# First norm from the loaded columns, two heads multiplied in quarters, an fp32 pooling product and a new order in the front of a decoder layer on eight cores

## The diff under test

The five row tiles of x and their loads go. ScalarE squares each 1 MB unit of `x_cols` after it has landed, GpSimd (units 0 and 1) and VectorE (units 2 and 3) add the squares up to one tile of 128 x 512, and TensorE sums that over the partitions with a matmul against ones; mean, root and reciprocal are then computed on 128 x 512 values. Heads 0 and 1 are multiplied together, a quarter of each with each unit of x, and their weights are loaded in quarters between the units of x, the first of which comes in four parts. Ten small matmuls stand ahead. The pooling product is one fp32 matmul per tile on the unsplit weights, where there were three on the split ones. `lru_last` and `conv_last` leave in one store. The gate weights (`w_rg`) are loaded ahead of unit 5, the identity ahead of unit 10, and the places of the units and of each head's work in the order are new.

```diff
+WARM = 10
+BY_POOL = 2
+SPREAD_AT = (2, 2)
 X_UNITS = KC // X_PER
-ROW_TILES = [(r, min(P, HALO_AT - r)) for r in range(0, HALO_AT, P)] + [(HALO_AT, GROWS)]
...
-STREAM = [("ux", 0), ("ux", 1), ("ux", 2), ("po", 0), ("po", 1), ("ux", 3), ("po", 2), ("po", 3), ("ux", 4),
-          ("po", 4), ("po", 5), ("ux", 5), ("po", 6), ("po", 7), ("ux", 6), ("ga", 0), ("ga", 1), ("ga", 2),
-          ("ux", 7), ("ga", 3), ("ga", 4), ("ga", 5), ("ga", 6), ("wp", 0), ("ga", 7)]
+STREAM = [("ux", 0), ("ux", 1), ("ux", 2), ("po", 0), ("po", 1), ("po", 2), ("ux", 3), ("po", 3), ("po", 4), ("ux", 4),
+          ("po", 5), ("po", 6), ("ux", 5), ("po", 7), ("ga", 0), ("ux", 6), ("ga", 1), ("ga", 2), ("ux", 7),
+          ("ga", 3), ("ga", 4), ("ga", 5), ("wp", 0), ("ga", 6), ("ga", 7)]
 STREAM += [("out", k) for k in (*range(HEADS, KC), *range(HEADS))]
 STREAM += [("up", b * KC + k) for b in range(BLOCKS) for k in range(KC)]
 STREAM += [("down", k) for k in range(FK)]
 INDEX = {key: w for w, key in enumerate(STREAM)}
-GATE_AT = [INDEX[key] for key in (("po", 1), ("po", 2), ("po", 4), ("po", 6), ("ga", 0), ("ga", 2), ("ga", 3), ("ga", 7))]
+GATE_AT = [(6, 1), (7, 0), (8, 0), (9, 3), (12, 2), (15, 2), (19, 0), (22, 0)]
 UX_BANK = [0, 1, 5, 0, 1, 0, 1, 0]
+WHOLE = [INDEX["wp", 0]]
 W_PARTS = 4
-FIRST_ROWS = 3
-LOADS = ([("w", 0)] + [("x", r) for r in range(X_UNITS)] + [("w", 1)] + [("row", t) for t in range(FIRST_ROWS)] + [("w", 2)]
-         + [("row", t) for t in range(FIRST_ROWS, len(ROW_TILES))] + [("w", w) for w in range(3, len(STREAM))])
+TOGETHER = 2
+LOADS = [("x", r) for r in range(X_UNITS)] + [("w", w) for w in range(len(STREAM))]
 LOAD_OF = {key: r for r, key in enumerate(LOADS)}
+PARTED = [LOAD_OF[key] for key in (("x", 0), ("w", 0), ("w", 1))]
 GA_END, PO_END, OUT_END = INDEX["ga", GK - 1], INDEX["po", GK - 1], INDEX["out", HEADS - 1]
 UP_END = [INDEX["up", (b + 1) * KC - 1] for b in range(BLOCKS)]
 LAST = len(STREAM) - 1
...
 SLOT = {w: w % SLOTS for w in range(len(STREAM))}
-ROWS_AFTER = {t: 1 if t < FIRST_ROWS else 2 for t in range(len(ROW_TILES))}
-NORM_AFTER = 2
+MEANS_AFTER, NORM_AFTER = 3, 4
 UX = [INDEX["ux", m] for m in range(HEADS)]
-EVAC_AFTER = [NORM_AFTER + 1, NORM_AFTER + 2] + [u + 3 for u in UX[2:]]
...
+EVAC_AFTER = [4, 6, 6, 10, 12, 15, 18, 20]
+GATES_AFTER = [8, 9, 11, 11, 14, 17, 21, 24]
+DECAY_AFTER = [8, 9, 11, 11, 14, 17, 21, 24]
+ROOT_AFTER = [8, 9, 11, 12, 14, 17, 21, 24]
+SCAN_AFTER = [8, 9, 11, 12, 15, 18, 21, 24]
+POOL_ROWS_AFTER = 20
+TURN_POOL_AT = 20
+POOLED_AFTER = 21
+Y_POOL_AFTER = 24
+GATE_ROWS_AFTER = 27
+TURN_GATE_AT = 26
+GELU_AFTER = 29
+Y_LRU_AFTER = 32
+X2_AFTER = 41
+R2_AFTER = 47
...
-        after = place("pooled_hi", [P, HEADS, T], F32R, x_lo_at)
-        after = place("pooled_lo", [P, HEADS, T], F32R, after)
+        after = place("pooled", [P, HEADS, T], F32, x_lo_at)
...
-        place("diagonals", [P, COLS], F32, at[0] - 4 * COLS)
+        place("squares", [P, X_PER, COLS], F32, lru_at)
+        place("square_sums", [P, COLS], F32, lru_at + 4 * X_PER * COLS)
+        place("more_squares", [P, X_PER, COLS], F32, 4 * UNIT * (RAW + SLOTS - 1))
...
+        def halves(w):
+            return TOGETHER * (W_PARTS - 1) + w + 1 - sum(whole <= w for whole in WHOLE)
         def high_done(w, part=W_PARTS - 1):
-            return hi_ready, w + part + 1
+            return hi_ready, (TOGETHER * part + w + 1 if w < TOGETHER else halves(w))
         def low_done(w, part=W_PARTS - 1):
-            return lo_ready, w + part + 1
+            return lo_ready, (TOGETHER * part + w + 1 if w < TOGETHER else halves(w))
         def used(w):
...
-            return raw_in[r % RAW], 16 * (r // RAW + (r % RAW > 0))
+            return raw_in[r % RAW], 16 * (r // RAW + (r % RAW not in PARTED))
...
             sp.dma_start(vec[:], d["vec"]).then_inc(vec_in, 16)
-            for c in range(W_PARTS):
-                sp.dma_start(bank_part(raw_of(0), c), bank_part(d["w_ux"][0], c)).then_inc(first_in[c], 16)
+            def load_part(w, c):
+                sp.dma_start(bank_part(raw_of(w), c), bank_part(d["w_ux"][w], c)).then_inc(first_in[w][c], 16)
+            load_part(0, 0)
+            for i in range(X_PER):
+                sp.dma_start(bank_part(raw_slot(LOAD_OF["x", 0]), i), bank_part(d["x_cols"][0], i)).then_inc(first_x_in[i], 16)
+            load_part(1, 0)
+            for c in range(1, W_PARTS):
+                load_part(0, c)
                 load(LOAD_OF["x", c])
-            for r in range(LOAD_OF["w", 1], RAW):
-                load(r)
-            sp.dma_start(ident[:], d["ident"]).then_inc(ident_in, 16)
-            for r in range(RAW, len(LOADS)):
-                if LOADS[r] == ("w", 4):
+                load_part(1, c)
+            for r in range(LOAD_OF["w", TOGETHER], len(LOADS)):
+                if LOADS[r] == ("w", 5):
                     sp.dma_start(w_rg[:], d["w_rg"]).then_inc(gates_in, 16)
+                if LOADS[r] == ("w", 10):
+                    sp.dma_start(ident[:], d["ident"]).then_inc(ident_in, 16)
                 load(r)
...
+            half = X_PER // 2
+            for r in range(BY_POOL):
+                squares = squares_of[r]
+                pool.wait_ge(x_squared, r + 1)
+                pool.tensor_tensor(squares[:, 0:half, :], squares[:, 0:half, :], squares[:, half:X_PER, :],
+                                   ALU.add).then_inc(squares_folded, 1)
+                pool.wait_ge(squares_folded, r + 1)
+                if r == 0:
+                    pool.tensor_tensor(square_sums[:], squares[:, 0, :], squares[:, 1, :], ALU.add).then_inc(squares_summed, 1)
+                else:
+                    pool.tensor_tensor(squares[:, 0, :], squares[:, 0, :], squares[:, 1, :], ALU.add).then_inc(squares_folded, 1)
+                    pool.wait_ge(squares_folded, r + 2)
+                    pool.wait_ge(squares_summed, r)
+                    pool.tensor_tensor(square_sums[:], square_sums[:], squares[:, 0, :], ALU.add).then_inc(squares_summed, 1)
...
-            pool.wait_ge(lru_done, HEADS)
-            pool.dma_start(d["lru_last"], h_own[:, :, T - SAMPLES:T]).then_inc(stored, 16)
-            pool.dma_start(d["conv_last"], conv_last[:]).then_inc(stored, 16)
+            pool.wait_ge(lasts_ready, 1)
+            pool.dma_start(d["lasts"], lasts[:]).then_inc(stored, 16)
...
             def lru_input(w, m, ks):
                 wh, wl = (v.rearrange("p (k e) -> p k e", k=KC) for v in split_of(w))
-                if w > 0:
-                    pe.wait_ge(*high_done(w))
-                    pe.wait_ge(*low_done(w))
+                part = ks.start // X_PER if w < TOGETHER else W_PARTS - 1
+                pe.wait_ge(*high_done(w, part))
+                pe.wait_ge(*low_done(w, part))
                 if ks.start == 0 and UX_BANK[m] in UX_BANK[0:m]:
                     pe.wait_ge(ext_ready, m - UX_BANK[0:m][::-1].index(UX_BANK[m]))
                 for k in range(KC)[ks]:
                     if m == 0:
-                        pe.wait_ge(*high_done(w, k // X_PER))
-                        pe.wait_ge(*low_done(w, k // X_PER))
                         pe.wait_ge(x_hi_ready, k + 1)
                         pe.wait_ge(x_lo_ready, k + 1)
                     for t, (a, x) in enumerate(((wh, x_hi), (wh, x_lo), (wl, x_hi))):
...
             def spread_norm():
                 pe.wait_ge(ones_set, 1)
-                pe.wait_ge(diagonals_ready, len(ROW_TILES))
-                for first, rows in ROW_TILES:
-                    mm = pe.matmul(ps[:, 4, first:first + rows], ones[0:rows, :], diagonals[0:rows, first:first + rows],
-                                   start=True, stop=True)
-                mm.then_inc(spread, 1)
+                pe.wait_ge(squares_summed, X_UNITS)
+                pe.matmul(ps[0:GROWS, 3, 0:1], square_sums[:, HALO_AT:COLS], ones[:, 0:1], start=True, stop=True)
+                pe.matmul(ps[:, 4, :], ones[:], square_sums[:], start=True, stop=True).then_inc(spread, 1)
+            def warm_up():
+                pe.wait_ge(ones_set, 1)
+                for _ in range(WARM):
+                    pe.matmul(ps[:, 7, 0:P], ones[:], ones[:], start=True, stop=True)
             def turn_gate():
...
             def pool_product(w):
-                pe.wait_ge(*high_done(w))
-                pe.wait_ge(*low_done(w))
-                pe.wait_ge(pooled_lo_ready, 1)
+                pe.wait_ge(*landed(LOAD_OF["w", w]))
+                pe.wait_ge(pooled_ready, 1)
+                whole = raw_of(w).rearrange("p (k e) -> p k e", k=HEADS)
                 for m in range(HEADS):
                     out = ps[:, 6 + m // 4, m % 4 * T:(m % 4 + 1) * T]
                     cols = slice(m % 2 * P, (m % 2 + 1) * P)
                     for i in range(2):
                         k = m // 2 * 2 + i
-                        whk, wlk = (v.rearrange("p (k e) -> p k e", k=HEADS)[:, k, cols] for v in split_of(w))
```

(149 more changed lines are left out.)

70 lines of the change are left out of this document (20 added, 50 removed).

## The program it belongs to

```python
def rmsnorm(x, g):
    return x * lax.rsqrt(jnp.mean(x * x, axis=-1, keepdims=True) + EPS) * g

def layer(x, ...):                       # D_MODEL 2048, W_LRU 1024, D_FF 8192
    proj = rmsnorm(x, norm_mix_g) @ w_in
    u_x, u_gate, u_pool = split(proj)    # 1024 columns each
    xc, new_conv = causal_conv(u_x, conv_buf, conv_w, conv_b)          # width 4
    hs, h_last = rg_lru(xc, lru_h0, pos, w_a, b_a, w_x, b_x, lam)      # 8 heads of 128, scan over time
    y_lru = hs * gelu(u_gate)
    y_pool, new_pool = pool_mix(u_pool, pool_buf, pos, w_pool, scale)  # windows 2, 4, 8, 16
    x = x + concat([y_lru, y_pool]) @ w_out
    f = relu(rmsnorm(x, norm_mlp_g) @ w_up)
    return x + (f * f) @ w_down, h_last, new_conv, new_pool
# then y = rmsnorm(x, norm_final_g); 512 prompt rows and 8 samples, all float32
```

## Baseline

| | before |
|---|---|
| median of 3 runs | 651.05 us (649.34 to 651.45) |
| the profiled execution | 649.2 us, span of its slowest core 647.4 us |
| PE, PEld busy | 600.6 us (93%), 376.0 us (58%) |
| DVE, ACT, POOL busy | 493.6 us (76%), 430.4 us (66%), 38.6 us (6%) |
| DMA | 189.43 MB, mean 293 GB/s |

### One profiled run, no edit

How to read it: one execution, slowest core, us unless ns; L and a number is a source line. 1 busy time by engine, 2 the same in 40 slices (tenths; PEclk the granted TensorE clock), 3 DMA queues, 4 the chain that set the end, 5 groups by cost and what they waited for, 6 DMA issues and landing times.

```text
span 647.4 us, 6416 instructions; the slowest of 8 cores (639.9 to 647.4 us)
## 1 busy us (share of the span) xinstructions
PE 600.6 (93%) x2506; PEld 376.0 (58%) x2506; DVE 493.6 (76%) x443; ACT 430.4 (66%) x350; POOL 38.6 (6%) x41
## 2 busy tenths in 40 slices
PE   1879999999799998999999999999999999999991
PEld 1657777767576555656665655656665544454550
DVE  2736898888778878776977987987987777777774
ACT  3755767777777756766667778768765665655662
POOL 1000000000111000002001204004000000000003
PEclk9999999999768887888889999999999999999996
DMA  8999976655549899999999999999999999999971
GB/s 257 334 243 345 341 247 195 196 170 173 186 148 224 218 313 348 348 348 354 324 344 346 343 350 339 333 332 342 340 340 337 345 337 340 339 340 338 344 229 34
DMA packets 29741, 189.43 MB, mean 293 GB/s; under 512 B 3295, under 2 KB 3599, under 8 KB 9096
## 3 DMA queue, kind: packets, MB, share of 16 engines
q1 hardware_dynamic: 29136, 187.43, 88.5%
q0 software_dynamic: 576, 1.60, 1.0%
HBM read 188.24 MB, written 0.78 MB: 292 GB/s over the span
## 4 chain that ended last, share of the span: by engine, by line
PE 64%; DMA 20%; DVE 5%; ACT 5%; issue 2%; SPq 1%; ACTq 0%; DVEq 0%
DMA raw<-w_down 16%; PE ps L451 16%; PE ps L448 15%; PE ps L446 15%; PE ps L497 9%; DMA raw<-w_ux 5%; PE ps L472 3%; ACT w_hi L633 3%; DVE raw_lo L811 2%; PE ps L509 2%; PE ps L478 2%; PE ps L567 1%; PE ps L534 1%; SPq L360 1%; SPq L377 0%
## 5 line engine op out<-in xcount | busy, mean ns | idle before, releaser
L811 DVE TENSOR_TENSOR raw_lo<-raw,w_hi 128x2048 fp32r<-128x2048 f32 x167 | 383.6, 2309 | 112.9 <-ACT w_hi L633 112.7
L633 ACT ACTIVATE w_hi<-raw 128x2048 fp32r<-128x2048 f32 x167 | 318.2, 1916 | 154.3 <-PE ps L451 70.3
L451 PE MATMUL ps<-raw_lo,f_hi 128*68 128x512 f32 x252 | 70.0, 399 | 5.0 <-DVE raw_lo L811 4.6
L448 PE MATMUL ps<-w_hi,x_lo 128*68 128x512 f32 x256 | 73.8, 413 | 0.0
L451 PE MATMUL ps<-raw_lo,x_hi 128*68 128x512 f32 x256 | 73.6, 412 | 0.0
L446 PE MATMUL ps<-w_hi,x_hi 128*68 128x512 f32 x256 | 73.4, 411 | 0.0
L497 PE MATMUL ps<-x_hi,w_hi 128*128 128x512 f32 x128 | 52.2, 408 | 20.9 <-DVE x_lo L1030 13.7
L446 PE MATMUL ps<-w_hi,f_hi 128*68 128x512 f32 x252 | 69.1, 396 | 0.7 <-ACT w_hi L633 0.6
L448 PE MATMUL ps<-w_hi,f_lo 128*68 128x512 f32 x252 | 68.4, 393 | 0.0
L451 PEld LDWEIGHTS ps<-raw_lo,f_hi 128*68 128x68 f32 x252 | 32.3, 138 | 36.4 <-DVE raw_lo L811 19.1
L451 PEld LDWEIGHTS ps<-raw_lo,x_hi 128*68 128x68 f32 x256 | 37.7, 147 | 25.4 <-issue 0.8
(11 more groups left out here) (167 smaller groups left out, 494.3 us busy)
## 6 DMA issues: line engine op xcount, KB each, us to landing
raw<-w_up SPq DMA_DIRECT2D x64, 1024.0 KB, 10.5
raw<-w_down SPq DMA_DIRECT2D x63, 1024.0 KB, 24.8
raw<-w_in SPq DMA_DIRECT2D x16, 1024.0 KB, 13.5
raw<-w_out SPq DMA_DIRECT2D x16, 1024.0 KB, 7.1
raw<-w_ux SPq DMA_DIRECT2D x7, 1024.0 KB, 19.6
raw<-x_cols SPq DMA_DIRECT2D x4, 1024.0 KB, 12.3
raw<-x_rows SPq DMA_DIRECT2D x3, 1024.0 KB, 22.6
raw<-w_ux SPq DMA_DIRECT2D x4, 256.0 KB, 10.6
```

The lines of the kernel that those rows point to most:

```text
L448: pe.matmul(ps[0:rows, bank + c, :], low, wh[:, c * BANK:(c + 1) * BANK], start=False, stop=False)
L451: mm = pe.matmul(ps[0:rows, bank + c, :], high, wl[:, c * BANK:(c + 1) * BANK], start=False, stop=last)
L633: act.activation(split_of(w)[0], raw_of(w), ACT.Copy).then_inc(hi_ready, 1)
L811: dve.tensor_tensor(low, raw_of(w), high.bitcast(F32), ALU.subtract).then_inc(lo_ready, 1)
```

## Measured

New time over old: 0.983, so faster.

The changed kernel takes 639.45 us (median of 4 runs, 637.41 to 639.95), beside 650.21 us for the kernel before: a ratio of 0.983, 95% interval 0.9808 to 0.9853. The profiled execution took 639.93 us.

A forecast was written before the change was run, and what follows sets the result against it. TensorE bounds the front, the loads from about 218 us. Head 2 9 us earlier, 2 for the pooling rows and 1 for the half clock sum to 12 us, 651 to 639; 80% range 631 to 647.

The forecast's parts named there:

- head 2 beginning at 37 us: Front: head 2, begun at 45.8 us before, would begin near 37 us, 9 us earlier, reaching the end nearly whole.
- a wait for the pooling rows: Pooling: the new order may remove TensorE's 3.5 us wait for the pooling rows; counted as 2 us.
- a half clock behind long waits: TensorE gets a half clock after its long waits; 1 us was counted for it.
- bound by the loads alone: From about 218 us: loads run without a break at 349 GB/s, and what is left to load decides the end.
- ScalarE's work for a quarter: Front: ScalarE sets the quarters' pace, 2.56 for x, about 1.3 for weights, 1.9 for squares: 5.8 us against 5.5 of matmuls.
- the first product: Front: with x coming in parts, the first product was estimated at about 9.5 us; TensorE started at 13.3 us before.
- The last terms of the estimate: Front: four quarters end near 33 us, then a square and unit 2's split (1.9, 1.9, 2.3); head 2 near 37 us.
- what it saw ahead of head 2's unit: Front, kernel before: row tiles and gate weights stand ahead of head 2's unit, within 6.6 us of waits for heads 1 and 2.
- the rival for a slower kernel: Heads: closer packing makes TensorE wait for VectorE in several heads; 15 us of waits give 654 us; chance of slower 0.06.
- none for the pooling product: Pooling: the pooling product, with the spread, would cost TensorE about what it did before.

## Review

### Why the prediction came true in its time and not in its reasons

The prediction said 639 us and 639.45 was measured. Its sum was 12 us: 9 for head 2 beginning at 37 us, 2 for a wait for the pooling rows, 1 for a half clock behind long waits. Its largest term did not come at all, and the largest gain was in none of its terms. That the sum met the time is luck.

**The main cause.** About 8 of the 11 us hang on one small part of the change: the last hidden state is packed and leaves in one store, where a store before read it in pieces of 8 bytes. That store of 8 KB took 13.6 us to land on the slowest core and the weight loads behind it fell to 59 GB/s at 208 to 212 us, from the 340 they run at. In the changed kernel they run at 329 and 344 GB/s in the 8 us behind the store. With the two old stores put back into the changed kernel the ratio to the kernel before went from 0.983 to 0.9953, and to 0.9961 with them issued some 25 us later; 1.2 to 1.3% of 650 is 8 us. (Neither run had the changed kernel itself beside it on its chip; its ratio was measured twice elsewhere, as 0.983 and 0.9831.) The loads say the same on all eight cores: 239 to 246 GB/s over the first 240 us in the changed kernel, 224 to 234 with the old stores put back, some 3 MB or 8 to 9 us at 340 GB/s. In the kernel before, with the hidden state packed and still two stores, these landed in 6.1 and 6.2 us and the hole was gone, so the number of stores does not matter. But the store pays only where TensorE keeps up: the packed store alone, in the kernel before, brought nothing (ratio 0.9978), for the reason told below. The prediction put the one store in place of two at nothing, without giving a reason. The rate of the loads from 204 to 216 us, behind a mean of "busy", would have shown the hole: a DMA share of 1.00 with 59 GB/s is not a DMA at its limit. The Trainium skill, "DMA: Bandwidth & Descriptors", section "Rules for kernel authors", advises against a last dimension that is strided, which it says is moved element by element. Here the last dimension is whole but only two floats long; the traces have 8.7 to 19.3 us to land for such pieces, over all cores of three runs, beside 4.7 to 6.6 for packed ones.

**What bounds the kernel.** The loads from about 200 us on; the prediction said so, from 218 us. At 240 us the kernel before had 132.3 MB still to load (189.43 less 238 GB/s for 240 us) and the changed one 127.8 (185.23 less 57.4); the 4.5 MB are 13 us at 340 GB/s, of which 9.7 arrived on that core, part of the rest being lost to a lower rate (338 GB/s at 240 to 300 us, before 349). Nearly all of the 4.5 MB are the 4.2 MB of row tiles that are no longer loaded: what had been loaded by 240 us was the same, 57.1 and 57.4 MB, since the loads of the changed kernel run slower in the front (219 GB/s over the first 200 us, before 238) and win that back behind 200 us, where there is no hole. But this bound holds only while TensorE is at or near 2.4 GHz. In the kernel before with the one store alone, where the gain was nil, cores with a mean clock of 0.96 and more fell by 4 us, from 644.0 to 640.1, and cores that were granted 0.81 for a long stretch stayed at 648.5, since a unit took TensorE 3.15 us and its load 3.08. The slowest core decides. The prediction had the rest of the kernel as bound by the loads alone, and the row it read this from, the one of 240 to 300 us at 349 GB/s, showed a clock of 0.79.

**Head 2 at 37 us: this step failed, and it was 9 of the 12 us.** It began at 46.7 us, against 45.8 before. The estimate had ScalarE's work for a quarter right, 5.8 us against steps of 5.3 and 6.2 us between the later quarters. It failed in taking ScalarE to set the pace from the start, and GpSimd to cost nothing; of the 9.7 us that it missed by, the loads account for about 6.5 and GpSimd for 3.2.

The loads first. The first part of x took until 11.0 us to arrive, so the first product came at 12.7 us and not at 9.5. The second unit of x landed only at 21.4 us, so the first quarter took 10.4 us and not 5.8. The unit of head 2 landed at 38 to 39 us, little earlier than before (40.9). The loads were slower: 242 GB/s at a DMA share of 0.99 at 10 to 20 us, where before it was 356 at the same share, and 5.9 MB by 30 us against 8.8. It fits that more of them come in parts of 256 KB, but no run changed that alone. The many small issues also put the issue of head 2's unit at 16.2 us, where it had been 11.0.

Then GpSimd. Its additions of the squares slow VectorE: four `x_lo` took 5.87 us and not 2.74, a quarter of `raw_lo` 2.49 and not 0.69. VectorE then ended the last `x_lo` so late that its own additions of squares, 2.6 us from 41.8 us, stood ahead of the split of head 2's unit. Without GpSimd's additions (the first norm then takes half of x) both durations were back, VectorE's additions were hidden behind ScalarE's split, and head 2 began at 43.5 us, as soon as its unit, landed at 39.1 us, was split. The Trainium skill, "SBUF — State Buffer", section "Who interferes with whom", states that a VectorE instruction with two inputs in SBUF contends with a GpSimd instruction that reads SBUF; these traces agree.

Two smaller points. The last terms of the estimate as written, 33 us and then 1.9, 1.9 and 2.3, add up to 39 us; they make 37 only if the square of 1.9 is the one already counted in the fourth quarter. And of what it saw ahead of head 2's unit in the kernel before, only the row tiles were there: that unit was issued at 11.0 us, the gate weights at 29.6. The ten small matmuls at the start ended at 5.0 us, 7.6 us ahead of the first product, and TensorE was at half clock (0.43 us for a matmul, later 0.23) for some 5 us behind that gap, where it had been 6 before.

**The heads between 60 and 165 us** were the place of the rival for a slower kernel: waits of TensorE for VectorE in the new order. The loss happened, at two thirds of the 15 us it named: TensorE needed 106.6 us from head 2 to the last head, where it had needed 96.0. TensorE waited 7.0 us in that stretch, before 0.5, but only 0.9 of it is put down to VectorE directly; 2.8 are for the gates' activations and 2.2 for ScalarE's split of a unit. The clock was 0.91 at 60 to 80 us and at 100 to 120, where it had been 1.00, which costs another 3 to 4 us of TensorE's work. The reciprocal of the norm on 128 x 512 values, 3.35 us, is on the chain of waits at 56 to 60 us, with four more steps of 2.5 us behind it; the old one worked on 5 columns.

**The pooling.** The prediction counted 2 us for the wait for the pooling rows and none for the pooling product. The wait of 3.5 us is gone whole, and with it the half clock (1.2 GHz) that TensorE had at 168 to 172 us behind it; the product fell from 7.9 us, most of it at half clock, to 3.7. From the last head to the first `w_out` TensorE now takes 24.4 us, before 36.2.

**What three small edits give.** In the kernel before, the product alone gave a ratio of 0.997; store and product 0.9881; with the pooling rows a unit earlier as well 0.9801, the same as the whole change within the intervals. The last two are from a chip on which no core of the kernel before was granted 0.81 for long, and the changed kernel itself was not measured beside them. There the three small edits give as much as the whole change gives elsewhere, within some 4 us, and the large ones (the norm from the columns, the two heads in quarters, the 4 MB of row tiles not loaded, the order of the heads) cancel each other or bring less than these runs can see. The loads show how they cancel: with the three edits the eight cores had loaded 61 to 63 MB by 240 us and had 127 to 128 MB to go, the changed kernel 57 to 59 MB and 126 to 128 to go. The 4.2 MB that the changed kernel need not load, its front loads too late.

**What stays open.** On a chip where two thirds of the cores had the lower clock the store alone brought nothing, so there the gain may need the changed front as well. The changed front had the lower clock less often: with the old stores in it 12 of 80 cores had a mean clock of 0.92 to 0.945, beside 146 of 216 of the kernel before on the same chip. Which part of the front does that was not found; the product alone left 58 of 72 there, and the three small edits together were not run on such a chip. It may be that the waits in the heads pay back part of their cost in this way; that is not shown.

### What to carry to other kernels

Put the rate beside the busy share in every stretch of the loads: a share of 1.00 at a small fraction of the usual GB/s was here a transfer in tiny pieces, and even one of 8 KB cost a kernel that lives from its loads 8 us; pack it in SBUF first. But ask in the same stretch whether TensorE, at the clock it is granted there, can use the loads that come back. Do not count GpSimd as free beside a VectorE operation with two inputs in SBUF. A sum that hits the time proves none of its terms: here head 2 missed by 10 us, the heads behind it by 11 and the store by 8 the other way, and only single edits put back or taken alone showed which of them was real.

### What was not expected of the hardware

- One store of 8 KB in 8 byte pieces took 8.7 to 19.3 us to land and left the loads of the other queue at 14 to 76 GB/s in some 4 us stretches; packed it landed in 4.7 to 6.6 us, with the loads at 329 and 344 GB/s behind it in the changed kernel. (In the kernel before with the three small edits single windows behind the packed store fell to 125 to 239 GB/s on five cores; why is open.)
- VectorE's operations on two SBUF tiles took 2.1 to 3.6 times as long beside GpSimd's additions (2.74 to 5.87 us, 0.69 to 2.49 us).
- In the kernel before, cores 0 and 1 were granted 0.81 at 190 to 240 us while cores 2 and 3 of the same die had 0.98 and 0.97. The Trainium skill, "TensorE: Matmul & The Clock Gate", Part 1, tells of a current limiter that takes the whole die to 13/16 of the clock (0.8125); the level agrees, but here it held for two cores of the die and not for the other two.
- The same kernel took 650 to 659 us on different chips, more than half of what the change brought.
